# Attention: where VectorE sums and inverts a block's softmax denominators in its order of work

**Profiler page.** How to read it: one execution, slowest core, us unless ns; L and a number is a source line. 1 busy time by engine, 2 the same in 40 slices (tenths; PEclk the granted TensorE clock), 3 DMA queues, 4 the chain that set the end, 5 groups by cost and what they waited for, 6 DMA issues and landing times. The chain is left out here.

```text
span 1513.0 us, 31344 instructions
## 1 busy us (share of the span) xinstructions
PE 1422.6 (94%) x12965; PEld 1262.4 (83%) x12965; DVE 899.3 (59%) x1201; ACT 641.4 (42%) x1077; POOL 237.4 (16%) x243
## 2 busy tenths in 40 slices
PE   7999999999899999999999998879699999999994
PEld 6999988888799999999999998459666777777773
DVE  5677636865765444344444756653547777777776
ACT  4344535442333232222332522752535556666561
POOL 0111016765120000000111101330040000000002
PEclk8999999999999999999999999999799999999997
DMA  6677422001533333332334532014267988888886
GB/s 186 214 288 263 137 66 63 2 2 31 167 99 90 106 83 83 105 89 57 96 96 135 143 73 75 1 32 137 74 217 254 290 288 292 291 288 280 269 279 247
DMA packets 170203, 226.48 MB, mean 150 GB/s; under 512 B 11545, under 2 KB 135090, under 8 KB 170010
## 3 DMA queue, kind: packets, MB, share of 16 engines
q1 hardware_dynamic: 160246, 191.44, 40.5%
q0 software_dynamic: 8976, 30.88, 5.7%
q10 hardware_dynamic: 862, 2.50, 0.5%
HBM read 188.78 MB, written 38.28 MB: 150 GB/s over the span
## 5 line engine op out<-in xcount | busy, mean ns | idle before, releaser
L281 DVE TENSOR_TENSOR w_lo<-w_raw,w_hi 128x2048 fp32r<-128x2048 f32 (+1 forms) x70 | 151.6, 2171 | 95.2 <-ACT w_hi L273 95.2
L226 PE MATMUL P<-xf_hi,w_hi 128*128 128x260 f32 x704 | 199.0, 283 | 2.0 <-DVEq L1857 1.2
L226 PE MATMUL P<-xf_hi,w_lo 128*128 128x260 f32 x704 | 198.9, 283 | 0.0
L226 PE MATMUL P<-xf_lo,w_hi 128*128 128x260 f32 x704 | 198.2, 282 | 0.0
L273 ACT ACTIVATE w_hi<-w_raw 128x2048 fp32r<-128x2048 f32 (+1 forms) x71 | 128.2, 1810 | 126.2 <-PE P L226 114.3
L226 PE MATMUL P<-xa_hi,w_hi 128*128 128x260 f32 x512 | 145.7, 285 | 4.5 <-DVE xa_lo L324 4.5
L226 PE MATMUL P<-xa_hi,w_lo 128*128 128x260 f32 x512 | 145.6, 284 | 0.0
L226 PE MATMUL P<-xa_lo,w_hi 128*128 128x260 f32 x512 | 145.1, 283 | 0.0
L226 PEld LDWEIGHTS P<-xf_hi,w_hi 128*128 128x128 f32 x704 | 132.5, 188 | 2.6 <-issue 1.4
L226 PEld LDWEIGHTS P<-xf_hi,w_lo 128*128 128x128 f32 x704 | 132.4, 188 | 0.0
L226 PEld LDWEIGHTS P<-xf_lo,w_hi 128*128 128x128 f32 x704 | 132.4, 188 | 0.0
(11 more groups left out here) (569 smaller groups left out, 3417.1 us busy)
## 6 DMA issues: line engine op xcount, KB each, us to landing
raw_more_moe<-in_moe_w_gu_dram SPq DMA_DIRECT2D x64, 512.0 KB
w_raw<-in_moe_w_gu_dram SPq DMA_DIRECT2D x64, 512.0 KB, 5.9
w_raw<-in_dense_w_gu_dram SPq DMA_DIRECT2D x44, 512.0 KB, 4.9
expert_out<-zeros POOLq DMA_DIRECT2D x40, 512.0 KB, 4.1
w_raw<-in_a_w_in_dram SPq DMA_DIRECT2D x32, 512.0 KB, 5.0
raw_more_moe<-in_moe_w_down_dram SPq DMA_DIRECT2D x32, 512.0 KB
w_raw<-in_moe_w_down_dram SPq DMA_DIRECT2D x32, 512.0 KB, 5.6
w_raw<-in_dense_w_down_dram SPq DMA_DIRECT2D x16, 384.0 KB, 4.0
```

The source lines that it names most:

```text
L226: ins = nc.tensor.matmul(out[:, b], w, x[:, b * HALF:(b + 1) * HALF], start=(first and n == 0), stop=(last and n == 2))
L281: ins = nc.vector.tensor_tensor(lo, raw, hi.bitcast(F32), ALU.subtract)
```

**Starting point.**

- time, median of 3 (lowest to highest): 1509.8 us (1507.26 to 1510.74)
- profiled execution, its own time: 1514.73 us
- its span in the trace: 1513.0 us
- first and last inversion of the attention blocks: 942.7 and 1005.5 us
- busy from 955 to 980 us (25 us): TensorE 20.53, ScalarE 19.27, VectorE 15.85, GpSimd 10.50 us
- granted TensorE clock, 942 to 955 and 955 to 1006 us: 0.86 and 1.00 of full speed
- TensorE waiting for divisions (L3051 on L3213), 940 to 1010 us: 9.3 us in 8 waits
- ScalarE's exponentials waiting for a shift (L2678 on L2670), same stretch: 2.2 us in 6 waits

**Reference program.**

```python
def sink_attend(s, sinks, v, spec):
    sink = sinks.astype(jnp.float32).reshape(B_KV_HEADS, B_GROUP)[:, :, None, None]
    m = jnp.maximum(jnp.max(s, axis=-1, keepdims=True), sink)
    p = jnp.exp(s - m)
    denom = jnp.sum(p, axis=-1, keepdims=True) + jnp.exp(sink - m)
    return jnp.einsum(spec, (p / denom).astype(v.dtype), v)
```

**Patch.** In the loop on VectorE, `finish(i + 1)` moves from behind `shift(i + 2)` and `low(i // 2 - 2)` to the front of the turn. Nothing is added or left out.

```diff
         finish(0)
         one_limit()
         for i in range(N):
+            if i + 1 < N:
+                finish(i + 1)
             if i + 2 < N:
                 weights.shift(dve, chain, i + 2)
             if i >= 4 and i % 2 == 0:
                 low(i // 2 - 2)
-            if i + 1 < N:
-                finish(i + 1)
             place(i)
```

**Predicted.** Prompt attention was read as bound by work passing between engines, none full, 4.34 us a block. Ten serial rounds of 4.6 us put block 15's inversion 1.5 us later; likeliest a slight loss, 1511.4 us, range 1508.5 to 1515.

**Effect.** Slower: a run takes 0.76% more time than it did.

| | before | after |
|---|---|---|
| time, median of 5 | 1508.0 us | 1521.23 us |
| ratio of after to before, 95% interval | | 1.0076 (1.0058 to 1.0095) |
| first and last inversion of the attention blocks | 942.7 and 1005.5 us | 943.7 and 1016.4 us |
| from the inversion of block 5 to that of block 15 | 963.24 to 1005.48: 42.24 us | 964.25 to 1016.42: 52.17 us |
| first product of the output projection | 1013.62 us | 1026.11 us |

The kernel became slower by 13.2 us in the medians. The range ended at 1515, and the slower case had a chance of 0.28. From the first inversion to the first transpose behind the output projection the trace counts 83.9 us before (1026.6 - 942.7) and 96.7 after (1040.4 - 943.7). The difference of 12.8 us is nearly all of the loss.

The account below looks back on a forecast made before the run.

Parts of the forecast that it names:

- the slower case: For the whole kernel, the outcome that the change makes it slower: chance 0.28, against same 0.67 and faster 0.05.
- The new round is serial, exponentials, sum, inversion, shift, 4.6 us: Prompt attention on VectorE and ScalarE: each block's steps follow one another, 4.54 us, some 4.6 with handovers, against 4.34 before.
- The shift keeps its 1.82 us: VectorE's shift in each prompt attention round: counted at 1.82 us (978.08 to 979.90), as read before the change.
- The blocks before are even, block 5's exponentials end at 960.8, and its sum follows at once: First attention blocks: taken as neither gain nor loss; ten rounds of 4.6 us are counted from about 960.8 to 1006.8.
- The earlier division no longer sets the pace: GpSimd's division in prompt attention starts about 2 us sooner; transposes, copies and low parts fit beside the serial round.
- The way to slower, about 1516 us: Attention blocks 2 to 4 also lose overlap, at most 2.15 us each for sum, inversion and shift; ends at about 1516.
- The end moves with block 15's inversion: Behind attention: the output projection waits for it, so the end moves with that inversion, 1.5 us later (about 1007.0, not 1005.5).

**Why the prediction was wrong.**

The main cause of the 13.2 us: with the sum and inversion ahead of the next block's shift, GpSimd's division starts when VectorE is in that shift, and the shift's multiply, with two operands in SBUF, stands until the division is over: 0.83 us in place of 0.16, 6.6 us in the ten rounds from block 5 to block 15. With the whole division held back until the shift was done, and nothing else changed, the multiply took 0.16 us, the round fell from 5.22 to 4.55 us, the ten rounds from 52.17 to 45.79 us, and the kernel took 1512.69 us against 1521.23 with the change and 1508.0 before it. Of the 12.8 us that the traces show from the first inversion to the end of the output projection, 6.4 go with the stall (52.17 less 45.79), 3.5 with the serial order, and 2.9 come behind the last inversion.

- *The new round is serial, exponentials, sum, inversion, shift, 4.6 us.* Right in its order and in its size without the stall: 4.55 us was measured as soon as division and shift were kept apart. The waits show it too: 22.3 us of exponentials waiting for shifts and 20.6 us of sums waiting for exponentials.
- *The shift keeps its 1.82 us.* Here the prediction failed: the shift, maximum and three small operations, took 2.47 us beside the division (974.78 to 977.25). Each duration was read where it ran alone: before, the divisions met VectorE in copies and maxima and not in the multiply, which took 0.16 us in all 16 blocks. The change moved the division under the shift, and I asked what the division would gain and not whom it would meet. The term was too small by 0.67 us a round. The trace of before had a sign of it, two of the sample's small operations of 0.35 and 0.73 us that ended with a division. The Trainium skill, "SBUF — State Buffer", section "Who interferes with whom", says that "A DVE instruction with two SBUF inputs contends with a GpSimd instruction that reads SBUF". This case agrees: 976.86 us for the end of the multiply, 976.85 for that of the division.
- *The blocks before are even, block 5's exponentials end at 960.8, and its sum follows at once.* This counted a lead that was not there. The blocks were even only up to block 4, whose exponentials ended 14.4 us after the first inversion before the change and 14.5 with it. The next round was already a long one, 5.22 us in place of 2.97, and block 5's sum then stood 0.64 us behind the low part of the sample's result. So the inversion of block 5 came 20.5 us after the first one, as before, and the lead of about 2 us was used up. (In the trace of before these exponentials end at 960.09; 960.8 was carried back from block 9.) The serial order alone then costs 3.5 us in the ten rounds (45.79 us with the division held back, 42.24 before) and not 1.5; in the medians that run lies 4.0 us above before.
- *The earlier division no longer sets the pace.* Right: TensorE's waits for it fell from 9.3 to 0.9 us, though 13.0 us of waits for VectorE's copies came in their place. It could have been a gain: with the sum and inversion ahead of the low part alone and still behind the shift, the kernel took 1504.18 us, 0.3% less than before.
- *The way to slower, about 1516 us.* It was a loss of overlap in blocks 2 to 4. Up to block 4 nothing was lost; the loss began with the round of block 5 and went on in every round after it, so place and price were both wrong.
- *The end moves with block 15's inversion.* It moved 2.9 us more. In the profiled execution after the change TensorE's clock was 0.68 of full speed between the last inversion and the output projection (1.00 before), the last block's eight transposes took 1.97 us in place of 1.09, and in the projection the clock was 0.78 in place of 0.87. (The clock has two levels in the rows, 1.00 and 0.50; a value between them is a mean over the stretch.) With the division held back the projection was at 0.87 and 13.0 us as before, and the stretch in front of it at 0.85. The prediction has no term for the clock. Why it fell stays open: it was 1.00 from 972 to 1013 us, in rounds in which TensorE was busy 7.2 us of 10, and 0.69 behind a stretch at the end, without scores left to make, in which it was busy 1.97 us of 4.5 (1010 to 1014.5). No run changed TensorE's pauses alone.

That the serial round alone makes the loss is refuted from the other side as well: with the maximum taken out of the serial chain, 1.2 us less a round, the ten rounds still took 51.70 us against 52.17, because another small operation then stood for 1.75 to 1.91 us, again until the division ended; the kernel took 1523.2 us.

**What to carry to other kernels.**

When an engine's work is moved earlier, look up what will run beside it at its new time, and whether VectorE operations with two SBUF operands, however small, would fall under a GpSimd operation; such a stall stands in no list of waits but in a duration that ends with the other engine's. In an in-order queue, putting a consumer (a sum) ahead of independent work (the next shift) makes that work wait for the consumer's producer: here two engines that overlapped took turns. Part of a reorder can be worth more than the whole (here 1504.18 us against 1521.23), so each thing that is overtaken should be priced by itself.

**What the runs showed that was not expected.**

- The stall falls on the first operation with two SBUF operands that starts while the division is under way, and lasts as long as the division still runs. At a start within 0.01 us of each other it went either way: with the maximum moved ahead, such an operation stood for 1.90 us beside a division of 1.89, or passed in 0.16 us beside one of 1.93. Beside a division of half the size, in the early blocks, it is shorter. The timeline after the change:

```profile
950.20 1.04 POOL L3213 TENSOR_TENSOR probs<-probs,p_stat 128x512 f32<-128x512 f32 x1 [3.38 <-DVE p_stat L3151]
950.73 0.53 DVE L2668 TENSOR_TENSOR p_stat<-p_stat,q_sums 128x4 f32<-128x4 f32 x1
```

The division of 512 elements a partition runs from 950.20 to 951.24, and the multiply, begun at 950.73, ends at 951.26. Its length is set by the division, not by its own 4 elements.

- Maxima read from PSUM (1.21 to 1.23 us), copies from PSUM (0.68 us) and an inversion of one operand (0.16 to 0.18 us) lasted as long beside a division as without one. So did the low part, a subtraction with one operand in PSUM and one in SBUF: 0.69 us under a division after the change, 0.68 (at 979.82) with none beside it before. So it is the operands in SBUF that count, not their number alone.

```profile
1016.68 1.90 POOL L3213 TENSOR_TENSOR probs<-probs,p_stat 128x1024 f32<-128x1024 f32 x1 [3.32 <-DVE p_stat L3151]
1016.71 0.69 DVE L3162 TENSOR_TENSOR xb_lo<-P,xb_hi 128x512 fp32r<-128x512 f32 x1
```

- Half of the division beside the maximum was free: with its first 1.04 us there and the rest behind the shift, the rounds took 4.55 us, as with none of it there, and the kernel 1513.69 us against 1512.69 (ratios to before of 1.003 and 1.0022, whose intervals overlap).
